# Last layer norm of a decoder step: the bias add of four row tiles given to the Pool engine

## The chip, the cores and the metric

The kernel runs on one core of a Trainium2 chip. Its engines work side by side, each through its own instruction queue, and meet at semaphores: PE (TensorE, matrix products), DVE (VectorE), ACT (ScalarE), POOL (GpSimd) and SP (SyncE, which here only starts DMAs). The metric is the device time of one execution in microseconds (us), as the median of several runs. The profile gives one execution, with a row for each instruction.

## The reference, cut to what matters

One layer of a decoder step is computed for 512 prompt rows and 64 sample rows (8 sequences of 8 new tokens), each 1024 wide. Projection, convolution, attention branches and a mixture of experts come first; the last thing is a layer norm over the residual, the experts' output and a gated extra term:

```python
def layer_norm(x, g, b):
    xf = x.astype(F32)
    mu = xf.mean(-1, keepdims=True)
    var = jnp.square(xf - mu).mean(-1, keepdims=True)
    y = (xf - mu) * lax.rsqrt(var + LN_EPS) * g.astype(F32) + b.astype(F32)
    return y.astype(x.dtype)
...
    return layer_norm(x * DEEPNORM_ALPHA + ffn + ple, ln2_g, ln2_b)
```

Everything is float32. Here `g` is `ln2_g`, the weight vector, and `b` is `ln2_b`, the bias vector. The outputs that the change touches are `y_prompt` (512 rows); `y_sample` (64 rows) comes out of the same loop.

## The kernel before, in words

The 576 rows are five tiles (`NT` = 5): four prompt tiles of 128 rows (`QT` = 4) and one sample tile of 64. The tile of the residual is `res[:, i, :]` in SBUF, 1024 float32 wide. The vectors of both layer norms lie in `ln`, copied to all 128 partitions; `ln[:, 2, :]` is the weight and `ln[:, 3, :]` the bias of the last one.

The end of the kernel, which is all that the change touches, runs in this order:

- **POOL**, after the last expert's rows are stored, gathers for every tile the two rows of each token that its two experts made: ten indirect DMAs (`pick_rows`, L2506), two for each tile. Behind them its queue holds only waits for stores of much earlier stages (`stage_out`, `v_out`).
- **PE** adds, in PSUM, the residual (a product with the identity, `residual(i)`, L1567) and the two picked rows times their gates (diagonal matrices, L1581), tile by tile; it counts up `weighed` after each. The first four tiles have their residual products ahead; the sample tile's come after tile 3, and wait until the banks of tile 0 have been read (`normalized`, L1576).
- **DVE** takes the row statistics of tile i from PSUM (two L2127, L2129, then L2130, which adds epsilon), then, for i > 0, applies `gain(i - 1)` to the tile before, then waits for ACT's square root and makes from it the scale (L2371, reciprocal) and the shift (L2372, minus mean times scale, on 128 x 1 elements, with two operands in SBUF).
- **ACT** takes the square root (L1757) and, when scale and shift are there (`rstd_ready`), writes the normalised tile from PSUM to `res` in one instruction of 128 x 1024 (L1844); it counts up `normalized`.
- **`gain(i)`** on DVE waits for `normalized`, multiplies the tile by the weight vector (L2361) and adds the bias vector (L2362); both are 128 x 1024 with two operands in SBUF. `link` makes the next DVE instruction that needs it wait for the completion of the one before. The add counts up `combined`.
- **SP** (L989 to L993) waits for `combined` of tile 0, starts the DMA of that tile to its output, and goes on so through the five tiles, the sample tile last.

The order on each engine is the order in which the program emits the instructions; nothing is reordered. The loop that sets DVE's order:

```python
for i in range(NT):
    m = token_rows(i)
    dve.wait_ge(weighed, i + 1)
    row_statistics(i, [bank(i, h) for h in range(2)])
    if i:
        gain(i - 1)
    dve.wait_ge(sqrt_ready, NT + i + 1)
    link(v.reciprocal(lnsd[0:m, 2:3], lnsd[0:m, 1:2]))
    v.scalar_tensor_tensor(out=lnsd[0:m, 3:4], in0=lnmv[0:m, 0:1], scalar=-1.0, in1=lnsd[0:m, 2:3],
                           op0=ALU.mult, op1=ALU.mult).then_inc(rstd_ready, 1)
gain(NT - 1)
```

Of the kernel before, what the change touches and what calls it, by code (L numbers as in the profile page):

```python
# [10 lines left out]
ALU = mybir.AluOpType  # L11
# [12 lines left out]
QT = SEQ // P  # L24
# [32 lines left out]
def token_rows(i):  # L57
    return P if i < NT - 1 else NS
# [303 lines left out]
def bass_hybrid_decoder_step_kernel(nc, A, C, O):  # L362
# [26 lines left out]
    with ctx:  # L389
# [3 lines left out]
        def sem(name):  # L393
            return ctx.enter_context(nc.semaphore(name))

        def sems(name, n):
            return [sem(f"{name}{i}") for i in range(n)]

        def view(off, *shape):
            n = int(np.prod(shape))  # L400
            flat = arena[:, off:off + n]
            if len(shape) == 1:
                return flat
            names = "abcde"[:len(shape)]
            sizes = {c: s for c, s in zip(names, shape)}
            return flat.rearrange(f"p ({' '.join(names)}) -> p {' '.join(names)}", **sizes)
# [67 lines left out]
        res = view(46720, NT, D)  # L474
        x1T = view(42112, KC, TOK)
        ln = view(38016, 4, D)
# [130 lines left out]
                 "act_y", "dve_y", "stored", "list")}  # L607
        picked_in = sems("picked_in", NT)
        combined, y_out = sem("combined"), sem("y_out")
        dve_chain, act_chain, pool_chain = sem("dve_chain"), sem("act_chain"), sem("pool_chain")  # L610

        block = ctx.enter_context(nc.Block())
# [32 lines left out]
        def chained(eng, chain):  # L645
            count = [0]

            def link(ins):

                count[0] += 1  # L650
                ins.then_inc(chain, 1)
                eng.wait_ge(chain, count[0])
            return link
# [117 lines left out]
        def _(sp):  # L771
# [215 lines left out]


            for i in range(NT):  # L989
                sp.wait_ge(combined, i + 1)  # L990
                dst = O["y_prompt"][0, i * P:(i + 1) * P, :] if i < QT else O["y_sample"].rearrange("n t d -> (n t) d")
                sp.dma_start(dst, res[0:token_rows(i), i, :]).then_inc(y_out, 16)
            sp.wait_ge(y_out, 16 * NT)  # L993
# [857 lines left out]
        def _(dve):  # L1851
            link = chained(dve, dve_chain)
            v = nc.vector
# [5 lines left out]
            for n, (kind, a) in enumerate(proj):  # L1859
# [3 lines left out]
                if kind == "x_T":  # L1863
                    i, h = a
# [89 lines left out]
            def pair_biased(v, s):  # L1954


                if v >= 3 and s == 0:
                    dve.wait_ge(turned, pair_turned(v - 3))
                top, _, spare = pair_stat[v % 2]
                w = segments(PAIRS_P[v])[s]  # L1960
                for r in range(2):
                    n = 6 * v + 2 * s + r
                    dve.wait_ge(pair_scored, n + 1)
                    v_out = pair_seg(v, r, s, 0, w)
                    nc.vector.tensor_tensor_reduce(v_out, ps[:, n % 4, 0:w], pair_table(v, r, s, w), 1.0, CLAMP,  # L1965
                                                   ALU.add, ALU.min, top[:, r, s:s + 1]).then_inc(pair_read, 1)
                if PAIRS_P[v][0] == "dil" and s == 2:
                    dve.wait_ge(pair_read, 6 * v + 6)
                    nc.vector.tensor_reduce(spare[:, :, 2:3], top, AX_X, ALU.min).then_inc(pair_max, 1)

            def joint_scale(v):
                _, total, scale = pair_stat[v % 2]
                dve.wait_ge(pair_exp, pair_steps(v + 1))
                link(nc.vector.reciprocal(scale[:, :, 0:1], total[:, :, 0:1]))
                for r in range(2):
                    seg = pair_seg(v, r, 0, 0, sum(segments(PAIRS_P[v])))
                    nc.vector.tensor_scalar(seg, seg, scale[:, r, 0:1], None, ALU.mult).then_inc(pair_scaled, 1)

            def segment_scales(v):
                _, total, scale = pair_stat[v % 2]  # L1980
                dve.wait_ge(pair_exp, pair_steps(v + 1))
                link(nc.vector.tensor_scalar(total, total, TINY, None, ALU.max))
                link(nc.vector.reciprocal(scale, total))
# [259 lines left out]
            for n, (kind, a) in enumerate(later):  # L2243
# [12 lines left out]
                elif kind == "mix":  # L2256
                    m = token_rows(a)
                    x = res[:, a, :]
# [12 lines left out]
                elif kind == "x1_T":  # L2271
                    i, h = a
# [85 lines left out]
            def gain(i):  # L2358
                x = res[0:token_rows(i), i, :]
                dve.wait_ge(normalized, i + 1)  # L2360
                link(v.tensor_tensor(x, x, ln[0:token_rows(i), 2, :], ALU.mult))  # L2361
                v.tensor_tensor(x, x, ln[0:token_rows(i), 3, :], ALU.add).then_inc(combined, 1)  # L2362

            for i in range(NT):
                m = token_rows(i)
# [12 lines that stand above are left out]
        @block.gpsimd  # L2378
        def _(pool):
            link = chained(pool, pool_chain)  # L2380
# [116 lines left out]
            def all_stored():  # L2497
                pool.wait_ge(y_stored[0], 16 * N_PASS // 2)
                pool.wait_ge(y_stored[1], 16 * N_PASS // 2)

            def pick_rows(written):

                for i in range(NT):
                    m = token_rows(i)
                    for j in range(2):
                        pool.indirect_dma_start(picked[i][j][0:m], None, written,  # L2506
                                                bass.IndirectOffsetOnAxis(ap=dst_i[0:m, j, i:i + 1], axis=0))\
                            .then_inc(picked_in[i], 16)
# [22 lines left out]
            with pool.Else():  # L2531
                all_stored()
                pick_rows(y_d[0:N_PASS * P])
            for i in range(3):
                pool.wait_ge(stage_out[i], 96)
            pool.wait_ge(v_out, 160)
# [15 lines left out]
def build(nc, inputs):  # L2552
    arrays, A, C, O = {}, {}, {}, {}
    for group, values in ((A, inputs), (C, shape_constants())):
        for name, value in values.items():
            a = np.ascontiguousarray(value)
            arrays[name + "_dram"] = a
            group[name] = nc.dram_tensor(name + "_dram", a.shape, mybir.dt.from_np(a.dtype), kind="ExternalInput").ap()
    for name, shape in OUTPUTS:
        O[name] = nc.dram_tensor(name + "_out", shape, F32, kind="ExternalOutput").ap()  # L2560
    bass_hybrid_decoder_step_kernel(nc, A, C, O)
    return arrays
# [10 lines left out]
```

## Time and profile before

| | us |
|---|---|
| median of 3 runs | 1323.15 |
| lowest and highest of them | 1321.58, 1326.84 |
| the profiled execution's own time | 1324.31 |
| its span in the trace | 1322.6 |
| PE busy | 1264.3 (96% of the span) |
| DVE busy | 339.0 (26%) |
| ACT busy | 228.4 (17%) |
| POOL busy | 103.7 (8%) |

The profiled execution's own time holds 1.7 us outside its span. Times inside the trace are counted from the start of the span. A busy share is an average over all stages: what DVE or POOL does at the end is read in the end itself. A row of the timeline gives the start, the duration, the engine, the line of the kernel, the operation, what is written and read, the shapes and, in brackets, how long the engine had been idle before it and what ended that.

### The profile page before, as it was taken

The page shows a single profiled execution, that of the slowest core. Times are in us where ns is not written, and L with a number is a line of the kernel's source. Part 1 is how long each engine was busy: PE and PEld are TensorE (multiplying, and loading weights), DVE is VectorE, ACT ScalarE, POOL GpSimd, SP SyncE. Part 2 cuts the span into 40 slices and gives each one's busy share as a digit, 9 for nine tenths or more (in the row PEclk, how much of TensorE's full clock was granted, in tenths as well). Part 3 has the DMA queues.
Part 4 walks back from the last instruction along what each step waited for, and adds up shares of the span by engine and source line. Part 5 has one row for each costly group of instructions (what it writes and reads, how often), then busy time and mean ns, then how long its engine had stood idle before and what let it go on. Part 6 is the DMA issues. An engine that isn't in the chain of part 4 may idle for free.

```text
span 1322.6 us, 16002 instructions
## 1 busy us (share of the span) xinstructions
PE 1264.3 (96%) x6395; PEld 777.9 (59%) x6395; DVE 339.0 (26%) x1001; ACT 228.4 (17%) x550; POOL 103.7 (8%) x170
## 2 busy tenths in 40 slices
PE   7999999999989999999989999999998999999976
PEld 5777667778766667766667777444544443323322
DVE  2130002201176873222111111445311110202106
ACT  1001000000167883424100000001001010000002
POOL 1000001002040003030000000000310000000011
PEclk8999999999989999999999999999999999999998
DMA  9973233441312006554360300810559999999954
GB/s 274 123 144 70 86 118 111 127 117 42 103 69 63 1 2 200 155 178 128 93 197 0 127 1 0 297 73 17 171 188 356 326 324 366 378 358 396 398 222 166
DMA packets 127713, 217.13 MB, mean 164 GB/s; under 512 B 19360, under 2 KB 67424, under 8 KB 127477
## 3 DMA queue, kind: packets, MB, share of 16 engines
q1 hardware_dynamic: 113750, 179.78, 40.4%
q0 software_dynamic: 13888, 36.31, 10.9%
q8 instruction: 52, 0.85, 0.3%
q14 instruction: 23, 0.19, 0.0%
HBM read 192.28 MB, written 22.17 MB: 162 GB/s over the span
## 4 chain that ended last, share of the span: by engine, by line
PE 86%; DMA 6%; DVE 4%; SPq 2%; issue 1%; ACT 1%; POOL 0%; DVEq 0%; POOLq 0%; ACTq 0%
PE ps L1003 31%; PE ps L1449 11%; PE ps L630 10%; PE ps L1307 7%; PE ps L1458 5%; PE ps L1057 5%; PE ps L1137 3%; PE ps L1172 3%; PE ps L1148 3%; DMA arena<-expert_w_down_dram 2%; PE ps L1094 1%; DMA arena<-w_branch_nsa_dram 1%; PE ps L1242 1%; DMA arena<-c_pick_dram 1%; DMA arena<-c_neg_dram 1%
## 5 line engine op out<-in xcount | busy, mean ns | idle before, releaser
L1003 PE MATMUL ps<-arena 128*128 128x288 f32 x1696 | 417.1, 409 | 5.4 <-DMA arena<-w_branch_nsa_dram 4.6
L1003 PEld LDWEIGHTS ps<-arena 128*128 128x128 f32 x1696 | 323.3, 191 | 96.7 <-DMA arena<-w_branch_nsa_dram 5.1
L1449 PE MATMUL ps<-arena 128*32 128x512 f32 (+2 forms) x896 | 168.9, 595 | 1.8 <-DVE arena L2293 1.8
L630 PE MATMUL ps<-arena 128*128 128x512 f32 (+3 forms) x456 | 150.8, 542 | 1.9 <-DVE arena L2255 1.7
L1449 PEld LDWEIGHTS ps<-arena 128*32 128x32 f32 (+2 forms) x896 | 58.7, 130 | 108.2 <-issue 108.1
L630 PEld LDWEIGHTS ps<-arena 128*128 128x128 f32 (+1 forms) x456 | 66.9, 172 | 81.5 <-issue 80.2
L1307 PE MATMUL ps<-arena 128*128 128x288 f32 x384 | 99.0, 408 | 0.0
L1458 PE MATMUL ps<-arena 128*32 128x512 f32 (+2 forms) x448 | 87.6, 612 | 4.0 <-DMA arena<-expert_w_down_dram 3.7
L1307 PEld LDWEIGHTS ps<-arena 128*128 128x128 f32 x384 | 70.5, 190 | 20.0 <-issue 2.8
L1057 PE MATMUL ps<-arena 128*128 128x384 f32 (+1 forms) x192 | 63.9, 494 | 0.0
L1458 PEld LDWEIGHTS ps<-arena 128*32 128x32 f32 (+2 forms) x448 | 29.7, 132 | 54.7 <-issue 51.5
L1137 PE MATMUL ps<-arena 64*128 64x256 f32 (+4 forms) x288 | 55.3, 441 | 4.5 <-DVE arena L1965 2.9
L1965 DVE CUSTOM_DVE_ANT_0 arena<-ps,arena 128x31 f32<-128x31 f32 (+4 forms) x144 | 52.9, 407 | 10.0 <-PE ps L1148 6.2
L1057 PEld LDWEIGHTS ps<-arena 128*128 128x128 f32 x192 | 36.3, 190 | 26.6 <-issue 10.0
L2254 DVE TENSOR_TENSOR arena<-arena,ps 128x576 f32<-128x576 f32 x16 | 12.1, 754 | 154.5 <-PE ps L1003 154.5
L1658 ACT COPY arena<-ps 128x512 f32<-128x512 f32 (+1 forms) x84 | 42.9, 535 | 33.5 <-PE ps L1148 33.3
L1148 PE MATMUL ps<-arena 128*128 128x128 f32 (+1 forms) x300 | 45.8, 285 | 2.4 <-ACT arena L1658 1.8
L2310 DVE TENSOR_TENSOR arena<-arena,ps 128x512 f32<-128x512 f32 x12 | 8.3, 688 | 150.2 <-PE ps L1449 150.2
L1172 PE MATMUL ps<-arena 128*64 128x128 f32 (+1 forms) x600 | 46.0, 284 | 0.8 <-ACT arena L1658 0.8
L1648 ACT ACTIVATE arena<-arena 128x31 f32<-128x31 f32 (+4 forms) x96 | 45.4, 476 | 0.6 <-DVE arena L1965 0.6
L1148 PEld LDWEIGHTS ps<-arena 128*128 128x128 f32 (+1 forms) x300 | 31.3, 138 | 19.0 <-ACT arena L1658 9.8
L1172 PEld LDWEIGHTS ps<-arena 128*64 128x64 f32 (+1 forms) x600 | 31.8, 137 | 15.5 <-issue 10.1
(266 smaller groups left out, 854.6 us busy)
## 6 DMA issues: line engine op xcount, KB each, us to landing
arena<-expert_w_gate_dram SPq DMA_DIRECT2D x16, 2048.0 KB, 12.9
arena<-expert_w_up_dram SPq DMA_DIRECT2D x16, 2048.0 KB, 14.2
arena<-expert_w_down_dram SPq DMA_DIRECT2D x16, 2048.0 KB, 14.2
arena<-w_in_dram SPq DMA_DIRECT2D x7, 1536.0 KB, 7.5
arena<-w_in_dram SPq DMA_DIRECT2D x10, 1024.0 KB, 12.2
y_d<-arena POOLq DMA_DIRECT2D x12, 512.0 KB, 7.9
arena<-x_prompt_dram SPq DMA_DIRECT2D x8, 512.0 KB, 8.9
arena<-w_in_dram SPq DMA_DIRECT2D x2, 2048.0 KB, 36.4
```

The lines of the kernel that those rows point to most:

```text
L630: return lambda k: nc.tensor.matmul(product_rows(n, i, h)[:, 0:w], lhs(k)[:, i * P:i * P + m], rhs(k, h), start=(k == 0), stop=(k == chunk ...
L1003: mm = nc.tensor.matmul(bank(n, b)[:, 0:HALF], lhs(k), rhs[:, k, b * HALF:(b + 1) * HALF], start=(k == 0), stop=(k == chunks - 1))
L1057: mm = nc.tensor.matmul(bank(n, 0)[0:m, 0:w], xT[:, k, i * P:i * P + m], slot[:, k, :], start=(k == 0), stop=(k == KC - 1))
L1137: nc.tensor.matmul(ps[:, n % 4, 0:w], query, keys, start=True, stop=True).then_inc(pair_scored, 1)
L1148: mm = nc.tensor.transpose(turn_bank(n)[0:w, (2 * x + r) * P:(2 * x + r + 1) * P], pair_seg(v, r, s, a, w), ident)
L1172: mm = nc.tensor.matmul(dst[r * DH:r * DH + DH, 0:P], vals, part[0:w, 2 * x + r, :], start=(f == 0 and x == 0), stop=(f == len(fills) - 1 ...
L1307: mm = nc.tensor.matmul(dst, lhs[:, k, :], rhs[:, k, b * HALF:(b + 1) * HALF], start=(k == 0), stop=(k == chunks - 1))
L1449: mm = nc.tensor.matmul(ps[rows, up_bank(p, j), :], xgT[p % 3][:, k, rows], matrix(r, j)[:, k, :], start=(k == 0), stop=(k == KC - 1))
L1458: mm = nc.tensor.matmul(ps[rows, 5 + h, :], hT[p % 2][:, k, rows], matrix(r, 2)[:, k, 512 * h:512 * h + 512], start=(k == 0), stop=(k == 3))
L1648: nc.scalar.activation(seg, seg, ACT.Exp, bias=top[:, r, s:s + 1], scale=-1.0, accum_out=total[:, r, s:s + 1]).then_inc(pair_exp, 1)
L1658: nc.scalar.copy(ring[x % RING][0:w, 0:wide, :], turn_bank(n)[0:w, 0:wide * P].rearrange("p (a q) -> p a q", q=P)).then_inc(act_turned, 1)
L1965: nc.vector.tensor_tensor_reduce(v_out, ps[:, n % 4, 0:w], pair_table(v, r, s, w), 1.0, CLAMP, ALU.add, ALU.min, top[:, r, s:s + 1]).then_ ...
```

## The change

For the four prompt tiles DVE's product with the weight vector counts up a new semaphore, `gained`. POOL, behind its gathers, waits for it tile by tile, adds the bias vector to the tile in place and counts up another, `shifted`. SP waits for `shifted` before it stores a prompt tile. The sample tile keeps both instructions on DVE, and `combined` is now counted by that tile alone.

```diff
+        gained, shifted = sem("gained"), sem("shifted")
...
             for i in range(NT):
-                sp.wait_ge(combined, i + 1)
+                if i < QT:
+                    sp.wait_ge(shifted, i + 1)
+                else:
+                    sp.wait_ge(combined, 1)
                 dst = O["y_prompt"][0, i * P:(i + 1) * P, :] if i < QT else O["y_sample"].rearrange("n t d -> (n t) d")
...
             def gain(i):
                 x = res[0:token_rows(i), i, :]
                 dve.wait_ge(normalized, i + 1)
-                link(v.tensor_tensor(x, x, ln[0:token_rows(i), 2, :], ALU.mult))
-                v.tensor_tensor(x, x, ln[0:token_rows(i), 3, :], ALU.add).then_inc(combined, 1)
+                if i < QT:
+                    v.tensor_tensor(x, x, ln[0:token_rows(i), 2, :], ALU.mult).then_inc(gained, 1)
+                else:
+                    link(v.tensor_tensor(x, x, ln[0:token_rows(i), 2, :], ALU.mult))
+                    v.tensor_tensor(x, x, ln[0:token_rows(i), 3, :], ALU.add).then_inc(combined, 1)
...
                 pick_rows(y_d[0:N_PASS * P])
+            for i in range(QT):
+                pool.wait_ge(gained, i + 1)
+                nc.gpsimd.tensor_tensor(res[:, i, :], res[:, i, :], ln[:, 3, :], ALU.add).then_inc(shifted, 1)
             for i in range(3):
                 pool.wait_ge(stage_out[i], 96)
```

## Rows read from the trace of the kernel before

**Rows 1.** The page, busy time, share of the span and instructions of each engine

```profile
PE 1264.3 (96%) x6395; PEld 777.9 (59%) x6395; DVE 339.0 (26%) x1001; ACT 228.4 (17%) x550; POOL 103.7 (8%) x170
```

**Rows 2.** Windows of the end: stretch, length, each engine's busy time (instructions), clock, DMA

```profile
1311.00:1315.00 4.00, 0.00 (x0) 0.00 (x0) 3.86 (x9) 1.41 (x2) 0.00 (x0) 0.88 0.32 131
```

**Rows 3.** Chain of waits of the end: start, duration, what

```profile
1289.45 8.82 PE ps L1581 x16
1298.29 1.31 DVE arena L2127 x2
...
1316.79 1.23 DVE arena L2361
```

**Rows 4.** Timeline, DVE around the product with the weight, tiles 0 to 3

```profile
1299.93 1.22 DVE L2361 TENSOR_TENSOR arena<-arena 128x1024 f32<-128x1024 f32 x1
...
1301.18 1.23 DVE L2362 TENSOR_TENSOR arena<-arena 128x1024 f32<-128x1024 f32 x1
...
1302.33 0.16 DVE L2371 RECIPROCAL arena<-arena 128x1 f32<-128x1 f32 x1
...
1302.52 0.16 DVE L2372 SCALAR_TENSOR_TENSOR arena<-arena 128x1 f32<-128x1 f32 x1
...
1311.19 1.28 DVE L2127 BATCH_NORM_STATS2 arena<-ps 64x6 f32<-64x512 f32 x2
...
1312.81 1.21 DVE L2361 TENSOR_TENSOR arena<-arena 128x1024 f32<-128x1024 f32 x1
```

**Rows 5.** Timeline, PE's last products

```profile
1289.45 15.67 PE L1581 MATMUL ps<-arena 128*128 128x512 f32 x32 [4.25 <-DMA arena<-y_d,arena]
...
1306.82 3.59 PE L1581 MATMUL ps<-arena 64*64 64x512 f32 x8
```

**Rows 6.** Timeline, the last gather on POOL and the last store on SP's queue

```profile
1293.85 0.91 POOL L2506 DMA_INDIRECT arena<-y_d,arena  x1 [0.30 <-issue]
...
1319.29 0.56 SPq L992 DMA_DIRECT2D y_sample_out<-arena  x1
```

**Rows 7.** DMA issues of the end: KB each, median us to landing

```profile
y_prompt_out<-arena SPq DMA_DIRECT2D x4, 512.0 KB, 2.6
y_sample_out<-arena SPq DMA_DIRECT2D x1, 256.0 KB, 2.9
```

**Rows 8.** POOL's groups by shape: busy us, mean ns

```profile
L2426 POOL COPY arena<-arena 64x64 f32<-64x64 f32 x8 | 1.9, 234 | 0.5
...
L2412 POOL MEMSET arena<- 128x512 f32 x1 | 0.7, 738 | 0.0
L2413 POOL COPY arena<-arena 128x512 f32<-128x512 f32 x1 | 0.7, 719 | 0.0
```

**Rows 9.** Timeline, POOL's fills and copies and DVE beside them, 370 to 374 us

```profile
370.72 1.38 POOL L2411 MEMSET arena<- 128x1536 f32 x1 [5.18 <-DMA kv_sample_out<-arena]
370.85 1.46 DVE L1977 TENSOR_SCALAR arena<-arena 128x384 f32<-128x384 f32 x1
...
372.73 0.72 POOL L2413 COPY arena<-arena 128x512 f32<-128x512 f32 x1
...
372.90 0.41 DVE L1965 CUSTOM_DVE_ANT_0 arena<-ps,arena 128x256 f32<-128x256 f32 x1
```

**Rows 10.** DVE's line L1977, all its instructions: ns min/median/max

```profile
L1977 DVE TENSOR_SCALAR arena<-arena x16: 415/751/1457, 370.9 to 412.1; 128x384 f32<-128x384 f32 x4, 128x768 f32<-128x768 f32 x4, 128x1024 f32<-128x1024 f32 x4, 128x1280 f32<-128x1280 f32 x4
```

**Rows 11.** DVE's line L2046, and the timeline beside its first instruction

```profile
L2046 DVE TENSOR_TENSOR arena<-arena x4: 161/162/208, 560.3 to 623.3; 128x3 f32<-128x3 f32 x4
...
560.31 0.23 POOL L2448 COPY arena<-arena 128x48 f32<-128x48 f32 x1
560.34 0.21 DVE L2046 TENSOR_TENSOR arena<-arena 128x3 f32<-128x3 f32 x1
```

**Rows 12.** Timeline, a chain of POOL copies, each waiting for the one before

```profile
377.67 2.30 POOL L2426 COPY arena<-arena 64x64 f32<-64x64 f32 x8
```

## The prediction

> **What bounds the kernel now.** I read the page first, then the windows, the chain of waits and the timeline of the end. PE is busy for 96% of the span [rows 1], but that is an average, and the change lies behind PE's last work: from 1311 to 1315 us PE does nothing at all, while DVE is busy for 3.86 of 4.00 us [rows 2]. The chain of waits says the same from the other side: up to 1298.27 us it runs through PE's products, from there through DVE, to the last product with the weight at 1316.79 us [rows 3]. So for its last 24 us the kernel is bound by DVE, and an instruction less on DVE counts there.
>
> The step of that bound is one tile. The products with the weight start at 1299.93 us (tile 0) and 1312.81 us (tile 3), so a tile takes 12.88 / 3 = 4.29 us [rows 4]. What stands behind a product in DVE's queue matters most: the product of tile 0 ends at 1301.15, the bias add runs from 1301.18 to 1302.41, the reciprocal starts at 1302.33 and L2372, which makes the shift of the **next** tile, runs from 1302.52 to 1302.68 [rows 4]. From the end of a product to the end of L2372 are thus 1.53 us. On L2372 hangs everything further: ACT's normalisation, DVE's next statistics, the next product.
>
> PE's pace is just behind. Its L1581 products end at 1305.12 us for tile 3 [rows 5]; tiles 0 and 1 take it to 1298.27 [rows 3], so tiles 2 and 3 cost (1305.12 - 1298.27) / 2 = 3.43 us each, and the sample tile ends at 1306.82 + 3.59 = 1310.41 us [rows 5]. DVE takes that tile's statistics at 1311.19 [rows 4], 0.78 us later.
>
> **The change, part by part.**
>
> *DVE.* Four adds go: 1.23 us each with a gap of 0.03 [rows 4], 1.25 us from L2372's start. If nothing else happened, L2372 would end 0.28 us behind a product in place of 1.53. Three of the four savings would end in a wait for PE: a tile would need 4.29 - 1.25 = 3.04 us of DVE against 3.43 of PE, so the sample tile's statistics could start at 1310.43 at the earliest and gain only 0.76 us. The last add, that of tile 3, stands behind those statistics and is saved in full. Ceiling of the gain: 0.76 + 1.25 = 2.0 us.
>
> *POOL.* It gets four adds of 128 x 1024. Its last gather is done at 1294.76 [rows 6] and nothing but waits for long-finished stores stands behind, so there is nothing to delay. No two-operand POOL instruction is in the trace. The nearest rows are copies: 234 ns for 64 elements, 719 ns for 512 [rows 8], that is 1.08 ns an element over some 0.165 us. If two operands are read one after the other, the add costs 0.165 + 2048 x 1.08 ns = **2.38 us**, which I take. Lower end: both at once, at the pace of a fill (738 ns for 512 elements, 1378 for 1536 [rows 8, 9], 0.625 ns an element over 0.42 us): 1.06 us. Upper end: the copy's whole 719 / 512 = 1.40 ns for each of 2048 elements: 2.88 us. The Trainium skill (GPSIMD Engine Reference, section 3.1) gives 4497 ns for a POOL add of 2048 elements; half of that, an estimate of 2.25 us, would make the sum below 0.5 us smaller.
>
> *The semaphores.* A POOL copy that waits for the one before follows it by (2.30 - 8 x 0.234) / 7 = 0.06 us [rows 8, 12]. I take the same from DVE to POOL. So POOL's add starts 0.06 us behind the product, and L2372 0.11 us behind it (1302.52 against 1302.41, counted from the add that stands there now [rows 4]).
>
> *Do the two engines hold each other up?* The trace shows that they can. A fill on POOL runs from 370.72 to 372.10 us; a DVE instruction that starts 0.13 us after it, 128 x 384, takes 1.46 us [rows 9] where that line's shortest of the same shape takes 0.415 [rows 10]: it ends 0.21 us after the fill. Beside a POOL copy a DVE instruction with one operand in PSUM and one in SBUF still takes 0.41 us [rows 9]; so not all forms are held. For two operands in SBUF there is one witness, small as it is: a 128 x 3 product that starts 0.03 us into a POOL copy takes 208 ns, its three sisters 161 to 162 [rows 11]. L2372 has two operands in SBUF, and so has the product. I take it that each is held while POOL's add runs, and lets POOL wait if it is first. Then L2372 ends 0.06 + 2.38 + 0.12 = 2.56 us behind the product (0.12 for most of its own 0.16), where it now ends 1.53 behind it: **1.03 us more for each tile**, four times, **4.1 us**. Nothing takes that up: the tile's 5.3 us are above PE's 3.43, and between L2372 and the next product the same instructions run as now. With the ends of POOL's price (1.06 and 2.88 us) the four are -1.2 and +6.1 us.
>
> The rule that speaks against the change is in the Trainium skill (SBUF — State Buffer, section "Who interferes with whom"): a DVE instruction with two SBUF inputs and a POOL instruction that reads SBUF exclude one another for the whole instruction, and the earlier one wins; without the rule, by the rows on DVE's adds alone, the sum would be -2.0 us in place of +4.1. The rows at 370 and 560 us agree with it as far as they reach.
>
> *SP and the stores.* SP now waits for POOL's add before it stores a prompt tile, and the sample tile's store is queued behind that of tile 3. That store lands 2.6 us after its issue, the sample tile's 2.9 us after 1319.29 [rows 6, 7]. POOL's add of tile 3 ends before L2372 of the sample tile, from where 1.20 us of ACT and two DVE instructions follow; the add of tile 3 is some 3.8 us early. So I cost the later stores at nothing; that cover would be gone if POOL's add ended after DVE's last one.
>
> *Sum.* The profiled execution's 1324.31 us (span 1322.6) + 4.1 = 1328.4. That execution is 1.16 us above the median of the runs, 1323.15; by the median **1327.2 us**, 0.3% slower, which is inside the 0.5% (6.6 us) that a measurement of this kernel can tell from no change.
>
> **The rivals.**
>
> 1. *L2372 slips in ahead of POOL.* Its lead or lag is 0.05 us, from two readings of 0.06 and 0.11; a slower wake-up of POOL turns it round. Then POOL starts about 0.27 us behind the product and ends 2.65 behind it; L2372 is free, but the next tile's product waits for POOL. A tile takes 2.70 + 1.22 = 3.9 us. The product of tile 2 ends at 1308.99, POOL's add at 1311.64; the statistics of the sample tile start with PE at 1310.43, the product of tile 3 at 1312.05 (1.62 later, as 1312.81 is behind 1311.19 now [rows 4]) and ends at 1313.27; POOL's add ends at 1315.92, and the last product starts at 1315.97 in place of 1316.79 [rows 3]: -0.8 us, **1322.3**. For it: POOL's wake-up from DVE is in no row. Against it: a copy chain wakes in 0.06 us.
>
> 2. *The engines don't hold each other up.* The witness with two SBUF operands is 46 ns of one small instruction, and the fill at 370 us is another form. Then the ceiling holds: -2.0 us, **1321.1**. POOL's 2.38 us would fit into PE's 3.43.
>
> 3. *Slower by more than 0.5%.* POOL's add is dearer than copies let expect. With L2372 held, the cost is four times what POOL takes above 1.35 us (1.53 - 0.06 - 0.12), and 6.6 us are passed from an add of 3.0 us on; at 3.2 us it is 4 x 1.85 = 7.4 us, **1330.5**. For it: no such instruction has run here, and spans on POOL are rough. Against it: the dearest reading of the rows is 2.88 us.
>
> **How the numbers follow.** Forecast (L2372 held, POOL's add 1.06 to 2.9 us) 0.48; rival 1, 0.22; rival 2, 0.22; rival 3, 0.08. The predicted time is that of the forecast. The range takes in rival 2 with less than 1 us for the scatter of medians, 1320.4, and the forecast nearly to its dear end, 1323.15 + 5.85 = 1329.0; rival 3 and what scatter puts outside are left out. The forecast's own range is 1322.0 to 1329.0. Slower by over 0.5%: rival 3 with part of the forecast's upper edge under the scatter of the runs, 0.09. Faster by over 0.5%: no case gives it, scatter alone, 0.03. Within 0.5%: 0.88.
>
> **What would show it.** In the changed kernel's timeline L2372 starts about 0.1 us behind each product of tiles 0 to 3 and lasts some 2.4 us in place of 0.16, ending just behind POOL's add; the products are 5.3 us apart; ACT's idle time ahead of L1844 grows by about 1 us a tile; the sample tile's store starts near 1323.4 us. Rival 1 shows L2372 at 0.16 us and long products; rival 2 shows both at their old lengths and statistics that wait for PE at 1310.4. An add on POOL under 1.35 us would make the forecast wrong in its sign even with L2372 held.

## The result, and the profile after

The changed kernel takes **1331.45 us** in the median of 6 runs (1325.79 to 1335.55), the kernel before, measured beside it, 1323.97 us (6 runs). The ratio is 1.0042 with a 95% interval of 1.0023 to 1.0061: slower by 5.6 us, with an interval of 3.0 to 8.1 us. (The ratio is the estimate on record and not the quotient of these two medians, which lie 7.5 us apart.) The forecast had the direction and the mechanism (L2372 held by POOL's add), but its time was 1327.2 us and its range ended at 1329.0: the measured time lies outside.

First the timeline of the changed kernel's end, one tile of it: start, duration, engine, line, operation, what is written and read, shapes, idle time before and its releaser. DVE's product is now L2366, POOL's add L2543, the shift L2379 (L2361, none and L2372 before).

```profile
1304.96 1.29 DVE L2131 BATCH_NORM_STATS2 arena<-ps 128x6 f32<-128x512 f32 x2 [1.08 <-PE ps L1585]
...
1306.61 1.22 DVE L2366 TENSOR_TENSOR arena<-arena 128x1024 f32<-128x1024 f32 x1
...
1307.74 0.15 DVE L2378 RECIPROCAL arena<-arena 128x1 f32<-128x1 f32 x1
1307.91 2.34 POOL L2543 TENSOR_TENSOR arena<-arena 128x1024 f32<-128x1024 f32 x1 [6.16 <-DVE arena L2366]
1307.93 2.34 DVE L2379 SCALAR_TENSOR_TENSOR arena<-arena 128x1 f32<-128x1 f32 x1
1310.19 1.28 DVE L2131 BATCH_NORM_STATS2 arena<-ps 128x6 f32<-128x512 f32 x2
...
1310.30 1.20 ACT L1848 ACTIVATE arena<-ps,arena 128x1024 f32<-128x1024 f32 x1 [3.37 <-DVE arena L2379]
...
1311.82 1.22 DVE L2366 TENSOR_TENSOR arena<-arena 128x1024 f32<-128x1024 f32 x1
```

The product ends at 1307.83 us. POOL's add starts 0.08 us later, L2379 0.10 us later, and L2379, an instruction on one element a row, now takes 2.34 us instead of 0.16 [rows 4]. It ends at 1310.27, 0.02 us behind POOL's add. From the product's end to L2379's end are 2.44 us, where 1.53 were before. ACT's idle time before its normalisation says the same from the other side: 3.37 us, and 2.46 in this row of before:

```profile
1302.71 1.20 ACT L1844 ACTIVATE arena<-ps,arena 128x1024 f32<-128x1024 f32 x1 [2.46 <-DVE arena L2372]
```

The products are 5.2 us apart (1306.61 to 1311.82), 4.29 before.

The end of the same trace, with the last of the four adds:

```profile
1323.50 2.34 POOL L2543 TENSOR_TENSOR arena<-arena 128x1024 f32<-128x1024 f32 x1 [2.85 <-DVE arena L2366]
1323.53 2.32 DVE L2379 SCALAR_TENSOR_TENSOR arena<-arena 64x1 f32<-64x1 f32 x1
...
1329.61 0.56 SPq L996 DMA_DIRECT2D y_sample_out<-arena  x1
```

I count from DVE's statistics of tile 1, which start when PE is done with it. Before, they started at 1298.29 us [rows 3] and the last store was issued at 1319.29 [rows 6], 21.00 us later. Now it is 1329.61 - 1304.96 = 24.65 us: **3.65 us more, 4 x 0.91**. That is the held shift, four times.

The store lands 2.9 us after its issue, as before. But the span ends 1333.8 - 1329.61 = 4.19 us after the issue, where it was 1322.6 - 1319.29 = 3.31. Those **0.88 us** are not in the forecast. The waits of SP's queue, longest in total first (us in total, times, longest), have the place. This is the changed kernel, from 1294 us on:

```profile
SPq L389 <- DMA y_sample_out<-arena: 2.4, 1, 2.4
SPq L389 <- PEq L389: 1.1, 1, 1.1
```

and this the kernel before:

```profile
SPq L389 <- DMA y_sample_out<-arena: 2.4, 1, 2.4
SPq L389 <- PEq L389: 0.2, 1, 0.2
```

L389 is the end of the program, where every engine drains and meets the others. The last store costs SP the same 2.4 us in both; behind it, the meeting takes 1.1 us instead of 0.2. These rows name PE, whose own drain had long been done (at 1317.2 us in the changed kernel); the instructions of that line show who is late. A drain is the row with which an engine's queue ends; in the kernel before, those of PE, ACT and DVE end within 0.1 us of the end of the engine's last work (durations in ns, then the start in us). Changed kernel:

```profile
L389 POOLq DRAIN  x1: 9840/9840/9840, 1323.8 to 1323.8; - x1
...
L389 DVEq DRAIN  x1: 1255/1255/1255, 1328.4 to 1328.4; - x1
...
L389 SPq DRAIN  x1: 13/13/13, 1332.7 to 1332.7; - x1
```

Kernel before:

```profile
L389 POOLq DRAIN  x1: 18602/18602/18602, 1287.0 to 1287.0; - x1
...
L389 SPq DRAIN  x1: 13/13/13, 1322.4 to 1322.4; - x1
```

POOL's drain ended at 1287.0 + 18.6 = 1305.6 us before, 17 us ahead of the end. Now it lasts until 1323.8 + 9.84 = 1333.6 us, 7.8 us behind the end of POOL's last add (1325.84) and 1.1 us behind the landing of the last store. So the trace gives the change 3.65 + 0.88 = **4.5 us** in the end of the kernel.

The profiled execution is 11.2 us longer than that of before. The other 6.7 us are the later start of tile 1's statistics, 1304.96 against 1298.29. The first experiments ask whether the change has anything to do with that.

### The profile page after: what moved, and what is told of

Read it like the earlier page. It is cut to its first block, busy times and chain, and to the rows that moved or that the text cites. A ratio compares the mean times of both kernels' runs of the same rounds, so it can differ in the third digit from the quotient of the medians.

```text
span 1333.8 us, 16004 instructions
## 1 busy us (share of the span) xinstructions
PE 1267.9 (95%) x6395; PEld 781.0 (59%) x6395; DVE 342.3 (26%) x997; ACT 228.3 (17%) x550; POOL 112.7 (8%) x174
## 3 DMA queue, kind: packets, MB, share of 16 engines
q0 software_dynamic: 13888, 36.31, 10.8%
## 4 chain that ended last, share of the span: by engine, by line
PE 85%; DMA 6%; DVE 4%; SPq 2%; issue 1%; ACT 1%; POOL 0%; DVEq 0%; POOLq 0%; ACTq 0%
PE ps L1007 31%; PE ps L1453 11%; PE ps L631 10%; PE ps L1311 7%; PE ps L1462 5%; PE ps L1061 5%; PE ps L1141 3%; PE ps L1176 3%; PE ps L1152 3%; DMA arena<-expert_w_down_dram 2%; PE ps L1098 1%; DMA arena<-w_branch_nsa_dram 1%; PE ps L1246 1%; DMA arena<-c_neg_dram 1%; DMA arena<-x_d,arena 1%
```

## The experiments

In all of them, "the end" is counted from DVE's statistics of tile 1. Each ratio is to the kernel before, run beside it.

**The change again, and the kernel before again.** No edit in either.

> The change once more, unedited, to see what of its time is in the end of the kernel and what is ahead of it. I measure the end as the stretch from PE's first L1585 product (L1581 before) to the issue of the sample tile's store: 1329.61 - 1296.12 = 33.49 us in the changed kernel's trace, 1319.29 - 1289.45 = 29.84 us in the trace of before. Theory A (all of the change's cost is L2379 held by POOL's add, and the rest of the first measurement is scatter ahead of the end): the stretch is 33.5 us again, and the median is 3 to 5 us above the kernel before. Theory B (the change also makes something ahead of the end slower, as the 6.7 us by which PE's first L1585 product was late in the changed kernel's trace could say): that product starts again at 1295 us or later, and the median is 7 us or more above the kernel before.

> The kernel before once more, unedited, for a second trace of it. The stretch from PE's first L1581 product to the issue of the last store should be 29.8 us under every theory. Theory A: the start of that product scatters from run to run by several us, so it may lie anywhere from 1287 to 1297 us here as well. Theory B: it lies within 2 us of 1289.5.

The change: median 1330.29 us (10 runs) against 1325.72 for before (33 runs, 1321.42 to 1329.82), ratio 1.0037 (1.0022 to 1.0051), or 4.9 us. In the new trace the statistics of tile 1 start at 1296.94 and the last store is issued at 1321.59, 24.65 us later as in the first; the span ends at 28.86 us, against 28.84. Counted as the expectation counts, from PE's first L1585 product, the stretch is 33.49 us, as Theory A has it. But that product starts at 1288.10, where the first trace had 1296.12:

```profile
1288.10 15.67 PE L1585 MATMUL ps<-arena 128*128 128x512 f32 x32 [3.97 <-DMA arena<-y_d,arena]
...
1296.94 1.29 DVE L2131 BATCH_NORM_STATS2 arena<-ps 128x6 f32<-128x512 f32 x2 [1.08 <-PE ps L1585]
```

The kernel before again: ratio 0.9999 (0.9984 to 1.0014), that product at 1288.59, the store at 21.01 us, the span's end at 24.38 us. My measure from that product was the worse one: here it gives 31.14 us instead of 29.8, because PE's first tiles took 16.96 us for 15.67; counted from the statistics of tile 1 the two traces of before agree within 0.07 us. So the end is fixed to hundredths of a microsecond, and what lies ahead of it scatters: over the ten traces of this study the statistics of tile 1 start between 1295.7 and 1305.0 us, with the change at 1296.9 and 1305.0. Theory B falls: the same kernel's end starts 8 us sooner in its second trace, and the 4.9 us of the ratio leave next to nothing beyond the 4.5 us of the end. The first trace's 6.7 us are put down to scatter; both late starts (1303.9 and 1305.0 us) were in kernels with adds on POOL, two of six, and none of four without, too few to say more.

**What is held: a shift with one tensor operand.**

```diff
-                v.scalar_tensor_tensor(out=lnsd[0:m, 3:4], in0=lnmv[0:m, 0:1], scalar=-1.0, in1=lnsd[0:m, 2:3],
-                                       op0=ALU.mult, op1=ALU.mult).then_inc(rstd_ready, 1)
+                v.tensor_scalar(lnsd[0:m, 3:4], lnmv[0:m, 0:1], lnsd[0:m, 2:3], -1.0, ALU.mult, ALU.mult).then_inc(rstd_ready, 1)
```

> The change, with the shift (minus mean times scale, 128 x 1) made by an instruction that has one tensor operand and takes the scale as a per-row scalar, in place of two tensor operands. POOL's adds stay. Theory A (POOL's add holds a DVE instruction with two operands in SBUF, and no other): the shift takes about 0.16 us again; the next tile's product, which has two operands in SBUF, is held until POOL's add ends; the stretch from PE's first residual-plus-experts product to the last store's issue is 29.84 - 0.8 = 29.0 us, 4.5 us less than in the changed kernel. Rival (POOL's add holds every DVE instruction that works on SBUF, or every one that starts while it runs): the shift still ends behind POOL's add, and the stretch stays at 33.5 us.

Timeline of its tile 1, of the product of tile 2 with POOL's add ahead of it, and of its last tile (L2368 is the sample tile's product):

```profile
1300.66 2.35 POOL L2542 TENSOR_TENSOR arena<-arena 128x1024 f32<-128x1024 f32 x1 [6.34 <-DVE arena L2366]
1300.68 0.21 DVE L2379 TENSOR_SCALAR arena<-arena 128x1 f32<-128x1 f32 x1
...
1304.17 2.34 POOL L2542 TENSOR_TENSOR arena<-arena 128x1024 f32<-128x1024 f32 x1 [1.16 <-DVE arena L2366]
...
1306.22 1.37 DVE L2366 TENSOR_TENSOR arena<-arena 128x1024 f32<-128x1024 f32 x1
...
1312.79 2.34 POOL L2542 TENSOR_TENSOR arena<-arena 128x1024 f32<-128x1024 f32 x1 [2.77 <-DVE arena L2366]
1312.81 0.21 DVE L2379 TENSOR_SCALAR arena<-arena 64x1 f32<-64x1 f32 x1
...
1314.29 1.91 DVE L2368 TENSOR_TENSOR arena<-arena 64x1024 f32<-64x1024 f32 x1 [1.27 <-ACT arena L1848]
...
1317.48 0.56 SPq L996 DMA_DIRECT2D y_sample_out<-arena  x1
```

The shift starts 0.02 us into POOL's add and is done in 0.21 us, as long as at 1296.47 us, where POOL does nothing: this instruction, with one tensor operand and a per-row scalar, is not held. The next instruction with two operands in SBUF is: the sample tile's product takes 1.91 us instead of 1.22, since POOL's add runs until 1315.13. It ends 1.07 us behind that add; so does the product of tile 1 (1.30 us), and that of tile 2 (1.37 us) by 1.08. One tensor operand is not free in every case: the 128 x 384 instruction of [rows 9] has operands of the same kind as the new shift, and beside POOL's fill it took 1.46 us instead of 0.415. This is what rival 1 of the prediction describes, a free shift and held products, brought about by the form of the instruction and not by the order. The store is issued at 19.77 us, 1.23 us ahead of before (expected 0.8). And yet the kernel isn't faster than before: ratio 1.0018 (1.0003 to 1.0034). Its span ends at 25.39 us, 5.62 us behind the issue of the store and 1.0 us later than before. POOL's last add ended at 1315.13, 7.97 us ahead of the span's end at 1323.1. The gain in front of the store went into the wait for POOL's drain.

**Nothing held: the product from PSUM as well.** On top of the last edit (`halved` views a row of 1024 as two halves of 512, as they lie in PSUM):

```diff
-                    pe.wait_ge(normalized, i - 3)
+                    pe.wait_ge(gained, i - 3)
...
-                nc.scalar.activation(res[0:m, i, :].rearrange("p (h c) -> p h c", h=2), pair(i)[0:m], ACT.Identity,
+                nc.scalar.activation(pair(i)[0:m], pair(i)[0:m], ACT.Identity,
...
+                product = v.tensor_tensor(halved(x), pair(i)[0:m], halved(ln[0:m, 2, :]), ALU.mult)
```

> As the kernel with the one-operand shift, and ACT writes the normalised tile back to PSUM, so that DVE's product reads one operand from PSUM and one from SBUF. PE's residual product of the sample tile then waits for DVE's product of tile 0 instead of ACT's normalisation. Theory A (only two operands in SBUF are held): neither shift nor product is held; products take 1.22 us, statistics wait for PE's pace of 3.43 us a tile, the saving is 0.76 us of that wait and 1.25 us of the last add, so the stretch is 29.84 - 2.0 = 27.8 us, and the kernel is 2 us faster than before. Rival (a product that reads its weights from SBUF is held as well, whatever the other operand): 29.0 us or more, with products longer than 2 us.

Timeline of its last tile:

```profile
1313.42 2.34 POOL L2545 TENSOR_TENSOR arena<-arena 128x1024 f32<-128x1024 f32 x1 [2.92 <-DVE arena L2367]
...
1314.88 1.22 DVE L2367 TENSOR_TENSOR arena<-ps,arena 64x1024 f32<-64x1024 f32 x1 [1.23 <-ACT ps L1848]
...
1317.38 0.56 SPq L996 DMA_DIRECT2D y_sample_out<-arena  x1
```

The product starts in the middle of POOL's add (until 1315.76), takes 1.22 us and ends at 1316.10, 0.34 us behind it; held, it would have ended some 1.07 us behind. With one operand from PSUM it isn't held. The store is issued at 19.03 us, 1.97 ahead of before, as expected (2.0). Again the time does not follow: ratio 0.9997 (0.9981 to 1.0013). The span ends at 25.45 us, 6.42 us behind the store's issue, and SP's last wait is the longest so far:

```profile
SPq L389 <- PEq L389: 3.2, 1, 3.2
```

In all four traces with POOL adds on four tiles, the span ends 7.96 to 8.04 us behind the last add. That made theory C.

**The drain by itself.** The kernel before, with one tiny fill on POOL behind everything, for which nobody waits:

```diff
                 pick_rows(y_d[0:N_PASS * P])
+            pool.wait_ge(combined, NT)
+            nc.gpsimd.memset(zeros_i[:, 0:1], 0)
```

> The kernel before, with all bias adds on DVE, and one tiny POOL fill (128 x 1) behind a wait for DVE's last add; nothing waits for that fill. I count from DVE's statistics of tile 1 (the second L2127 pair of the end), which PE's pace sets in all kernels: before, the span ended 24.31 and 24.38 us after it in two traces, 3.3 us behind the issue of the last store. Theory C (POOL's drain at the end of the program takes some 7.8 us behind POOL's last instruction, and ended the span of the changed kernel, where it stood 8.0 us behind the last POOL add in four traces of POOL adds): the last store is issued at 21.0 us as before, but the span ends about 8 us behind the fill, at 29 us, 4.6 us later than before, and the median is 3 to 6 us above the kernel before. Rival (the drain is long only after long POOL instructions, or the late end has another cause): the span ends at 24.4 us, the median is that of the kernel before.

Timeline, the two last instructions, then the drain and SP's last wait:

```profile
1317.77 0.56 SPq L992 DMA_DIRECT2D y_sample_out<-arena  x1
1317.80 0.10 POOL L2535 MEMSET arena<- 128x1 int32 x1 [24.41 <-DVE arena L2362]
```

```profile
L389 POOLq DRAIN  x1: 7747/7747/7747, 1318.1 to 1318.1; - x1
```

```profile
SPq L389 <- PEq L389: 5.2, 1, 5.2
```

A fill of 0.10 us makes the kernel 5 us longer. The store is issued at 21.02 us as before; the span ends at 29.35 us, 8.2 us behind the fill. Ratio 1.0039 (1.0024 to 1.0054), as much as the whole change. The drain doesn't need a long POOL instruction, only a late one. This is shown; why it takes 7.7 us is not, and a late wait on POOL without an instruction behind it was not run.

**The hold without the drain: POOL adds on three tiles.** In the change, `QT` becomes `QT - 1` in `gain`, in SP's loop and in POOL's, and SP's count of `combined` follows (`i - QT + 2`), since two tiles are now added on DVE. POOL's loop:

```diff
-            for i in range(QT):
+            for i in range(QT - 1):
                 pool.wait_ge(gained, i + 1)
```

> The change, with POOL's add on tiles 0 to 2 alone; tile 3 is added on DVE as before. All forms are those of the change. Theory A and C: L2379 is held three times, 3 x 0.91 = 2.7 us; POOL's last add ends 15.5 us after the statistics of tile 1, its drain 8.0 us later at 23.5, ahead of the last store, which is issued at 21.0 + 2.7 = 23.7 us and ends the span at 27.1: 2.7 us above before, where four tiles cost 4.5 (28.85 us). Rival (the drain has no part, and the span ends behind the last store in all kernels): four tiles cost 3.65 us, three 2.7, and in the changed kernel the store would have landed at the span's end; then the issue-to-end time of this run is 4.2 us as there, and not 3.35.

POOL's drain:

```profile
L389 POOLq DRAIN  x1: 9842/9842/9842, 1317.5 to 1317.5; - x1
```

The store is issued at 23.74 us, three times 0.91 behind before (expected 23.7); POOL's last add ends at 15.70 us, its drain at 23.4; the span ends at 27.10 us, 3.36 behind the issue as in the kernel before. Ratio 1.0016 (1.0004 to 1.0028). Three tiles cost 2.8 us in the trace (expected 2.7) and four 4.5: the fourth costs a hold and the drain's excess.

**The order alone, without POOL.** The kernel before, with `gain(3)` moved behind the scale and shift of the sample tile:

```diff
-                if i:
+                if 0 < i < NT - 1:
                     gain(i - 1)
...
+            gain(NT - 2)
             gain(NT - 1)
```

> The kernel before, with no add on POOL, and the sample tile's scale and shift made ahead of DVE's product and add of tile 3, so that ACT normalises the sample tile beside them. It shows what the order alone gives without POOL. Counted from the statistics of tile 1: DVE waits 0.27 us more for the square root, and ACT's 1.20 us, for which DVE waited, is covered; the last store is issued at 21.0 - 0.75 = 20.25 us and the span ends at 23.6 us: 0.7 us less than before, too little for a median to show.

Timeline of the sample tile:

```profile
1310.57 0.15 DVE L2371 RECIPROCAL arena<-arena 64x1 f32<-64x1 f32 x1 [0.27 <-ACT arena L1757]
...
1310.94 1.20 ACT L1844 ACTIVATE arena<-ps,arena 64x1024 f32<-64x1024 f32 x1 [0.41 <-DVE arena L2372]
...
1313.22 1.21 DVE L2361 TENSOR_TENSOR arena<-arena 64x1024 f32<-64x1024 f32 x1
```

DVE waits 0.27 us for the square root and no longer 1.27 us for ACT's normalisation. The store is issued at 19.99 us, 1.01 ahead of before, more than the 0.75 expected; the span ends at 23.29 us. Ratio 0.9987 (0.9977 to 0.9998), just clear of 1, where the expectation had held the gain too small for a median to show.

**All of it together.** One-operand shift, product from PSUM, POOL on tiles 0 to 2 alone, DVE's order changed for the last two tiles:

```diff
             for i in range(NT):
                 m = token_rows(i)
+                if i == NT - 1:
+                    gain(i - 1)
                 dve.wait_ge(weighed, i + 1)
                 row_statistics(i, [bank(i, h) for h in range(2)])
-                if i:
+                if 0 < i < NT - 1:
                     gain(i - 1)
...
+            shift(NT - 2)
             gain(NT - 1)
+            shift(NT - 1)
```

Here `gain` is the product alone and `shift` the bias add, not the 128 x 1 shift of L2379. SP's and POOL's loops are those of the run with three tiles.

> One-operand shift and product from PSUM as in the run before last, POOL's adds on tiles 0 to 2 alone, so that POOL is done early; DVE multiplies tile 3 in its wait for PE's sample tile, and adds the bias of tile 3 behind the sample tile's shift, while ACT normalises. Counted from the statistics of tile 1: POOL's last add ends at 12.2 us, its drain at 20.2 and no longer sets the end; the last store is issued at 18.6 us in place of 21.0, and the span ends at 22.0 us in place of 24.35. Theory A and C together: 2.4 us faster than before, a ratio near 0.998. Rival (a DVE instruction with an operand in PSUM is held as well at the places where it now meets POOL's adds, or the drain still ends last): 24 us or more.

Timeline of the last two tiles, POOL's last add first:

```profile
1307.94 2.34 POOL L2552 TENSOR_TENSOR arena<-arena 128x1024 f32<-128x1024 f32 x1 [1.09 <-DVE arena L2367]
...
1309.43 1.23 DVE L2367 TENSOR_TENSOR arena<-ps,arena 128x1024 f32<-128x1024 f32 x1 [1.24 <-ACT ps L1848]
1310.69 1.29 DVE L2131 BATCH_NORM_STATS2 arena<-ps 64x6 f32<-64x512 f32 x2
...
1312.98 1.21 DVE L2375 TENSOR_TENSOR arena<-arena 128x1024 f32<-128x1024 f32 x1
1313.09 1.17 ACT L1848 ACTIVATE ps<-ps,arena 64x1024 f32<-64x1024 f32 x1 [0.46 <-DVE arena L2387]
1314.29 1.22 DVE L2367 TENSOR_TENSOR arena<-ps,arena 64x1024 f32<-64x1024 f32 x1
...
1316.78 0.56 SPq L996 DMA_DIRECT2D y_sample_out<-arena  x1
```

No instruction of DVE is held, ACT's normalisation of the sample tile runs beside DVE's add, POOL's last add ends 6.5 us before the store is issued. The store is issued at 18.64 us (expected 18.6), the span ends at 21.96 us (expected 22.0), 2.35 less than before. The ratio is 0.9984 (0.9969 to 1.0000), 2.1 us: faster than the kernel before at the edge of what 12 runs resolve, and clearly faster than the change (1.0037, 1.0022 to 1.0051, in its second measurement). That POOL's part in it helps, beyond the order, is shown by the traces alone (21.96 us against 23.29 without POOL): the ratios of the two kernels, 0.9984 and 0.9987, can't be told apart.

## Why the prediction was right or wrong

**The bound** was right: the end hangs on DVE, and 0.91 us more for each step of it came out as 4 x 0.91 at the last store.

**The hold** was right, and so was the order. The Trainium skill (SBUF — State Buffer, section "Who interferes with whom") says that a DVE instruction with two SBUF inputs and a POOL instruction that reads SBUF exclude one another for the whole of it. The runs agree: 2.32 to 2.35 us with two operands in SBUF, 0.21 with one and a per-row scalar, 1.22 for a product with one operand in PSUM. The case of 46 ns that I had [rows 11] pointed the right way. The row at 370 us [rows 9], which I counted as agreeing, is another case: a fill, and a DVE instruction with one tensor operand and a per-row scalar. The rule as I gave it doesn't cover that one, and no run tried what holds it. The order was close, though: POOL was ahead by 0.08 against 0.10 us, where I had 0.06 against 0.11. Rival 1 was 0.02 us away, so that the order came out as forecast was luck.

**The size of the hold** was a little too large: 2.34 us for POOL's add against 2.38, and L2379 done 0.02 us behind it against 0.12, so 0.91 a tile instead of 1.03, 3.65 us instead of 4.1.

**Rival 1** had the right mechanism, too small a gain: 1.23 us at the store against 0.8. Of the 0.43 between them, some 0.19 are POOL's start, 0.08 us behind the product and not 0.27 (in that run the shift doesn't hold POOL up), 0.04 its shorter add, and 0.20 the held product, which ends 1.07 us behind POOL's add where I had 0.05 + 1.22. **Rival 2's** 2.0 us at the store came out as 1.97 once nothing was held. But neither would have given its predicted total: with POOL's adds on all four tiles the drain takes those gains back. **Rival 3** fell with the add at 2.34 us.

**The step of the mechanism that failed** is the one on POOL: "Its last gather is done at 1294.76 [rows 6] and nothing but waits for long-finished stores stands behind, so there is nothing to delay." Behind POOL's last instruction stood its own drain, which the prediction put at nothing. Before, it ended 10.8 us behind the last gather and 17 us ahead of the end. The change moved POOL's last instruction from 3.5 us ahead of tile 1's statistics to 20.9 us behind them, and the drain, which now ends 7.8 us behind that instruction, became the last thing to end. I asked what the other queues wait for and didn't ask what an engine does after its last row. It cost 0.9 us here, up to 5 us in the run with the fill.

**The range** failed on another step, the base: with the drain in it the sum would have been 1323.15 + 4.5 = 1327.7 us, still inside. The trace's 4.5 us on the median of the 33 later runs of before, 1325.72, give 1330.2 us; the change's second median is 1330.29. I had built on a median of three runs, 1323.15, which was 2.6 us low against those 33, and had let less than 1 us in for the scatter of medians, though the three runs themselves spread over 5 us. Of the 4.25 us between 1327.2 and 1331.45, 2.6 are that base, 0.9 the drain less 0.45 for the smaller hold, and the remaining 1.2 are within the scatter of the first six runs (1325.79 to 1335.55). Against the six runs of before that were measured beside it (1323.97) the base was only 0.8 low, and 3.0 stay for scatter; either way base and scatter make 3.8 of the 4.25. Why medians of the same kernel lie so far apart is not shown.

## What to carry to other kernels

An add handed to POOL costs DVE not only what it waits for, but every DVE instruction with two operands in SBUF that starts while POOL reads, however small; look for the smallest such instruction right behind the handed-over work, and give it one operand from PSUM or, where it is as small as the 128 x 1 shift here, one tensor operand and a per-row scalar (a wider one was held beside a fill [rows 9]). Before giving an engine the last work of a program, look at its drain. In these kernels POOL's last instruction had to end some 4.7 us before the last store was issued, or it ended the kernel itself: that is an estimate from the 8.0 us between its end and the span's, less the 3.3 us between the store's issue and the span's end. An add that ended 6.5 us ahead of that issue cost nothing, one that ended 3.8 us ahead cost 0.9 us. A range about a change of a few microseconds needs the scatter of the base in it as a term of its own.

## What the runs showed that I had not expected

POOL's drain at the end of the program ends 7.7 to 8.0 us behind POOL's last instruction where that is late, be that an add of 2.34 us or a fill of 0.10 (that one ended at 1317.90, the drain at 1318.1 + 7.75 = 1325.85); SP's takes 13 ns, and DVE's 1255 ns in the changed kernel, its last add's 1.22. What POOL does in that time no row shows, and it was not tried further. In the kernel before, the drain ended 10.8 us behind the last gather of 1294.76 us; in the other two traces where POOL's last work is that gather, 10.2 and 11.4. There the drain keeps step with the gather's transfer: it ends 3.8 to 4.0 us behind its landing in all three (1301.75 us and 1305.6 in the first). So it is not the same 7.8 us; what POOL does in either stretch stays open.
